# Attention probabilities: normalised by a product with a diagonal instead of by a division before the turn

## The edit

GpSimd no longer multiplies the probabilities in place. It writes a 128 x 128 matrix with the reciprocal sums of a half on its diagonal, the identity times a column, into a buffer of its own with two places. TensorE's turn is no longer a transposition against the identity but a product of each block of probabilities (stationary) with that diagonal (moving), which turns and divides it at once. GpSimd waits for the turns of the pair two before, whose place it writes again.

```diff
         col = held.enter_context(nc.sbuf_tensor(f"{name}_col", [P, 3, 6, 2], F32))
+        shares = held.enter_context(nc.sbuf_tensor(f"{name}_shares", [P, 2, 2, P], F32))
...
                     for t in range(len(pairs[p]["v"][j])):
-                        last = nc.tensor.transpose(ps_t[:, t * P:(t + 1) * P], prob[:, p % 3, j, t * P:(t + 1) * P], ident)
+                        last = nc.tensor.matmul(ps_t[:, t * P:(t + 1) * P], prob[:, p % 3, j, t * P:(t + 1) * P],
+                                                shares[:, p % 2, j, :], start=True, stop=True, skip_group_check=True)
                     last.then_inc(s["turned"], 1)
...
                 for p in range(n):
                     pool.wait_ge(s["inverse"], p + 1)
                     for j in range(2):
-                        nc.gpsimd.tensor_scalar(prob[:, p % 3, j, 0:wide(p)], prob[:, p % 3, j, 0:wide(p)], c(p, INV, j),
-                                                None, ALU.mult).then_inc(s["shared"], 1)
+                        if p >= 2:
+                            pool.wait_ge(s["turned"], 2 * (p - 2) + j + 1)
+                        nc.gpsimd.tensor_scalar(shares[:, p % 2, j, :], ident, c(p, INV, j), None,
+                                                ALU.mult).then_inc(s["shared"], 1)
```

## The program it belongs to

```python
def sink_softmax(logits, sinks):          # window: the sink is one more logit, cut off again
    sink = jnp.broadcast_to(sinks.reshape(ATT_KV_HEADS, ATT_GROUPS, 1, 1).astype(F32), logits.shape[:-1] + (1,))
    return jax.nn.softmax(jnp.concatenate([logits, sink], axis=-1), axis=-1)[..., :-1]
...
    prob = sink_softmax(jnp.concatenate([s_lat, s_ctx], axis=-1), sinks).astype(v.dtype)
    return (jnp.einsum('bkgqs,bskd->bqkgd', prob[..., :band], v_n)
            + jnp.einsum('bkgqc,bckd->bqkgd', prob[..., band:], v_ctx))
...
    p = jax.nn.softmax(s, axis=-1).astype(v.dtype)          # mla and fox, 8 heads
    outs.append(jnp.einsum('bhqk,bkhd->bqhd', p, v[:, :hi]))
```

## Baseline

| | |
|---|---|
| time, median of 3 runs | 2778.06 us (2774.15 to 2783.98) |
| profiled execution: time, span | 2776.88 us, 2775.1 us |
| busy PE / VectorE / ScalarE / GpSimd | 89% / 44% / 24% / 17% of the span |
| mean granted TensorE clock | 0.949 |
| window stage (687 to 758 us) | first, middle, last stretch: granted clock 0.75, 1.00, 1.00 |
| GpSimd's division, first to last start | window 687.5 to 751.5, mla 2416.8 to 2460.3, fox 2491.2 to 2535.1 us |

### Its profile

One profiled execution on the slowest core, in us unless ns is written; L12 is line 12 of the kernel. 1 busy time (PEld: TensorE's weight loads), 2 busy tenths in 40 slices (PEclk: granted clock), 3 DMA queues, 4 the chain that ended last, 5 costly groups with the idle time before them and its releaser, 6 DMA issues. The chain is left out here.

```text
span 2775.1 us, 59616 instructions
## 1 busy us (share of the span) xinstructions
PE 2469.1 (89%) x22364; PEld 1201.2 (43%) x22364; DVE 1220.5 (44%) x2153; ACT 674.2 (24%) x1448; POOL 481.0 (17%) x417
## 2 busy tenths in 40 slices
PE   7998888797899967999999989999997799789998
PEld 4565656565644432333333323333332444455444
DVE  2455565635474253444444444544445312642022
ACT  2334343332600121111111112111122221354000
POOL 0040404042700001111111111111112001354000
PEclk9999999897999978999999999999998799889999
DMA  7000000103083156999999996899896311010221
GB/s 293 23 7 25 8 26 7 63 3 124 33 335 129 65 217 254 418 423 425 423 423 424 423 425 272 366 424 424 344 404 239 104 68 48 16 62 9 76 76 61
DMA packets 116898, 554.02 MB, mean 200 GB/s; under 512 B 13681, under 2 KB 19313, under 8 KB 65298
## 3 DMA queue, kind: packets, MB, share of 16 engines
q1 hardware_dynamic: 99906, 514.00, 45.9%
q0 software_dynamic: 6912, 20.98, 2.0%
q10 hardware_dynamic: 9936, 16.96, 1.7%
HBM read 736.84 MB, written 16.52 MB: 271 GB/s over the span
## 5 line engine op out<-in xcount | busy, mean ns | idle before, releaser
L1529 PE MATMUL moe_gu_ps<-expert_w,xgT 128*32 128x512 f32 x6016 | 683.2, 601 | 62.9 <-PEq L1462 62.9
L1529 PEld LDWEIGHTS moe_gu_ps<-expert_w,xgT 128*32 128x32 f32 x6016 | 231.0, 111 | 497.8 <-issue 497.7
L1549 PE MATMUL moe_down_ps<-expert_w,actT 128*32 128x512 f32 x3008 | 346.4, 593 | 14.4 <-PEq L1462 14.4
L1450 ACT ACTIVATE xgT<-xt,ffn_shift,ffn_gain 128x64 f32<-128x64 f32 x384 | 137.6, 429 | 785.9 <-ACTq L1462 785.9
L1636 DVE COPY expert_w<-b_w 128x2048 f32 x188 | 231.9, 1233 | 176.8 <-DVEq L1462 169.5
L1549 PEld LDWEIGHTS moe_down_ps<-expert_w,actT 128*32 128x32 f32 x3008 | 114.6, 110 | 228.3 <-issue 227.6
L1441 POOL DMA_INDIRECT xg<-normed_rows,tokens x96 | 154.7, 1612 | 83.0 <-POOLq L1462 68.3
L1643 DVE TENSOR_TENSOR biased<-moe_gu_ps,b_gu 128x1024 f32<-128x1024 f32 x47 | 57.5, 1224 | 244.6 <-DVEq L1462 244.6
L1511 POOL COPY tokens<-token_of 128x2 uint32 x47 | 8.6, 182 | 812.8 <-POOLq L1462 812.8
L554 PE MATMUL b2p_ps<-b_w,b_hT 128*128 128x512 f32 (+1 forms) x320 | 121.9, 544 | 3.4 <-PEq L66 3.4
L554 PE MATMUL b2g_ps<-b_w,b_hT 128*128 128x512 f32 x256 | 111.7, 599 | 0.7 <-PEq L57 0.7
(11 more groups left out here) (611 smaller groups left out, 3548.0 us busy)
## 6 DMA issues: line engine op xcount, KB each, us to landing
expert_w<-in_w_experts SPq DMA_DIRECT2D x384, 1024.0 KB, 10.9
b_w<-in_w_experts SPq DMA_DIRECT2D x192, 1024.0 KB
late_w<-in_w_late SPq DMA_DIRECT2D x12, 2048.0 KB, 8.5
b_w<-in_w_in SPq DMA_DIRECT2D x10, 2048.0 KB, 7.5
slot_rows<-yb ACTq DMA_DIRECT2D x94, 128.0 KB
begin_w<-in_w_ada SPq DMA_DIRECT2D x4, 2048.0 KB, 15.2
mix_w<-in_w_in_tok SPq DMA_DIRECT2D x4, 2048.0 KB, 11.7
x<-in_w_rkv SPq DMA_DIRECT2D x4, 1536.0 KB, 6.5
```

The source lines that it names most:

```text
L1450: made = nc.scalar.activation(xgT[:, k, :, :], xt[:, :, k, :], ACT.Identity, scale=gain[:, k:k + 1], bias=shift[:, k:k + 1])
L1529: made = nc.tensor.matmul(ps_gu[UNIT * j:UNIT * j + UNIT, u, :], xgT[:, k, u, :], w[:, k, 512 * j:512 * j + 512], start=(k == 0), stop=(k ...
L1549: made = nc.tensor.matmul(ps_dn[to:to + UNIT, :], actT[:, u, c, :], w[:, i, at:at + 512], start=(c == 0), stop=(c == KD - 1), skip_group_c ...
```

## Measured

The kernel now needs 0.67% more time.

| | before | after |
|---|---|---|
| median of 6 runs | 2779.14 us (2774.15 to 2783.98) | 2796.48 us (2791.26 to 2800.7) |
| ratio, 95% interval | | 1.0067 [1.0055, 1.008] |
| span of the profiled execution | 2775.1 us | 2795.5 us |
| GpSimd busy | 481.0 us | 414.8 us |

A forecast was written before the change was run, and what follows sets the result against it. TensorE and GpSimd were taken to share the pace in the attention stages. Added passes of 36.5 us less 18.8 us of filled idle time gave +17.7, lowered to about +16: 2794 us, range 2784 to 2805.

The forecast's parts named there:

- The added passes: Attention stages, TensorE: each of 304 turns gets a second pass over 128 columns at 0.12 us, 36.5 us in all.
- GpSimd's wait vanishes: Attention stages: GpSimd writes 128 columns a half, 602 ns instead of 1883, so its wait should nearly vanish.
- All of that idle time is filled: TensorE's idle time ahead of its turns, 18.8 us over three attention stages, is filled, leaving +17.7 us.
- less a little: Narrow pairs at the stages' ends: a chain's wait may hide the second pass, so about +16 us instead of +17.7.
- The rival, a diagonal product as cheap as the turn: TensorE's turns: diagonal product costs no more than the turn, only waits go, 2778 - 17 = 2761 us; faster 0.05.

## Review

### Why the prediction was right in its sum, and where its inner terms were off

The main cause of the loss is the second pass of each turn on TensorE. A transposition of a 128 x 128 block is one pass; a float32 product with a diagonal is two, and the three attention stages turn 304 blocks. TensorE had little idle time in them, so 17.3 us of the second passes remained (2779.14 to 2796.48 us). With the product put in alone, GpSimd still dividing, the kernel was 28.2 us slower than before; with GpSimd relieved alone (and the division left out) it was 15.2 us faster. The change joins the two and the loss wins.

- **The added passes: right.** The prediction took two records for each product from the value products' count and 0.12 us for each added pass, 36.5 us. Measured: 0.124 us in the window stage (a turn of five blocks 1.31 us, before 0.69) and 0.113 in the mla stage (four blocks 0.98, before 0.53); 144 x 0.124 + 160 x 0.113 = 35.9 us, the fox stage counted like mla.
- **Plain passes, not the product as such: mostly.** Making each transposition twice, with no f32 product, cost 22.1 us of the 28.2 that the product alone cost. Ten transpositions take 1.24 us and the product's ten passes 1.31, so a small part is the product's own.
- **GpSimd's wait vanishes: right in the window stage.** Its instruction went from 1883 to 602 ns, and none of the products' idle time ahead of the turns was put down to it there any more (7.2 us before). In the mla stage 2.0 of 4.4 us stayed, before the first and last turns.
- **"All of that idle time is filled", 18.8 us: mis-sized.** TensorE's idle time ahead of the turns fell from 18.8 to 8.2 us, so 10.6 us were filled; its whole idle time in the stages (length less busy time) fell by the same 10.6. What stayed ahead of the turns, 2.3 us in the window stage and 3.0 and 2.9 in mla and fox, lies at the starts and ends of the stages, where waits for ScalarE's copies and GpSimd's first and last diagonals end it.
- **What the prediction did not have, the clock, filled the gap.** TensorE's busy time in the three stages grew by 28.8 us (157.3 to 186.1), not by the 35.9 that the passes take at full clock. The granted clock in the mla and fox stage rose from 0.90 and 0.91 to 1.00 and 0.97; a second profile of both kernels gave 0.93 and 0.91 against 1.00 and 1.00. The gap of 7.1 us is what is left over, not measured by itself. Products that the change does not touch show part of it: the score products of 512 columns took 9.1 us before and 7.4 after in each of the two stages, 3.4 us, and did so again in the second profiles. That the rest is the clock's, too, is argued.
- **So the total was right partly by luck.** The stages grew by 35.9 - 10.6 - 7.1 = 18.2 us; the prediction had 36.5 - 18.8 less a little. It counted 8.2 us more idle time as filled than was filled and left out a clock term of about 7, and the two errors nearly cancelled.
- **The rival, a diagonal product as cheap as the turn, fell** with the 288 records for 144 blocks. Its time came out near for a partly different reason: with GpSimd relieved and the turn left as a transposition the kernel took 2761.27 us, where the prediction had 2761, but of the 15.0 us that the stages lost about 9 were idle time and about 6 TensorE's shorter busy time, most of it in the mla stage at a granted clock of 0.98.

The two halves of the change share the idle time: the second passes fill it whether or not GpSimd is relieved. This is shown in the middle of the window stage. There the relief takes a step of a pair of five blocks from 4.42 to 3.92 us where the turns have one pass, and from 5.16 only to 5.15 where they have two. In the whole times it is not: 28.2 - 15.2 = 13.0 where 17.3 was measured, but each of the three differences is known to within some 3 to 7 us. In the three stages together the relief is still worth 7.4 us beside doubled turns (206.7 against 199.3), more than half of it by TensorE's busy time.

The Trainium skill, "TensorE: Matmul & The Clock Gate", section "Terms", calls transpose mode 4 times faster for FP32 and does not say than what. Here the ratio between an f32 product and a transposition of the same five blocks is 1.31 / 0.69 = 1.9, and the measurement decides.

The clock's part is only partly settled: it is shown that the fall at the start of the two stages went away with the change in both profiles, not why. In the mla stage it went away in every other kernel, too, in one profile of each: with GpSimd relieved alone, with the product alone and with the transposition made twice. In the fox stage the clock stayed at 0.91 to 0.92 in all three, so no part of the change lifts it by itself there. The wait for GpSimd ahead of the first turns, 1.65 us before and 0.7 with the change, does not decide it alone: with the product alone the wait was 1.66 us in the mla stage and the clock did not fall, and with GpSimd relieved alone it was 0.69 us in the fox stage and the clock fell. Nor is it enough that the turns are transpositions before and products after: the kernel that made each transposition twice had a granted clock of 1.00 in the mla stage, and in the second profile of the changed kernel the clock rose from 0.50 to 1.00 within a stretch of transpositions alone.

Both pairs of profiles also differ by about 3 us before the window stage begins (679.2 and 682.1 us; 681.6 and 684.8), where the programs are the same. Two executions of one kernel differ there by 2.4 to 2.7 us themselves, and it is left open.

### What to carry to other kernels

Folding a scaling into a transposition is not free in float32: it turns one pass into two, so count the records of a product and of a transposition in the trace before trading an elementwise operation for it. Relieve a second engine only as far as the first one still waits for it: of the idle time ahead of an instruction other waits may keep a part (with GpSimd relieved alone about 9 of 18.8 us went), and work added to the busy engine uses the same idle time up. Read the granted clock of both profiles before a gain is put down to a wait: with GpSimd relieved alone the mla stage gained more (5.9 us) than had been idle ahead of its turns (5.3), because the clock moved as well. Where a helper engine's instruction holds up the busy one, making that instruction smaller pays only if the busy engine's work stays what it was (here 15.2 us of gain, which the doubled turns turned into 17.3 us of loss).

### What the runs showed of the hardware

- An f32 product of 128 x 128 on 128 columns costs 1.9 times its transposition, and its weight loads are longer (192 against 141 ns at the median).
- With the change the mla stage ran at a granted clock of 1.00 in place of 0.90 to 0.93, and the same four score products took 1.88 instead of 3.62 us. With either part of the change alone it ran at 0.98 there. An estimate of what the clock gave back in the three stages is 7.1 us, the 35.9 us of added passes less the 28.8 by which TensorE's busy time grew.
- A stretch of f32 transpositions alone started at a granted clock of 0.50, after 9.16 us of idle time, and reached 1.00 before it ended (second profile of the changed kernel).
- GpSimd's multiplication by a column took 602 ns on 128 columns and 1883 on 640, so 2.5 ns for each column beyond 128.
